# Two nested tests of the routed-expert item loop in the other order

## The edit

On TensorE, ScalarE and VectorE the test `tokens > 0` is no longer the outer one. The test `tokens > P` comes first; `tokens > 0` is asked only in its Else, around the body of one block. The bodies, the semaphores and the loops of SyncE and GpSimd (which keep `tokens > 0` as their only test) are the same. The three parts of the diff are alike:

```diff
--- before.py
+++ after.py
@@ -1153,14 +1153,14 @@
               with pe.Fori(0, (layer * (MOE_ITEMS - DENSE_ITEMS) + DENSE_ITEMS) // 2) as pair:
                 for odd in range(2):
                   tokens = pe.value_load(item[0:1, 2, bass.ds(pair * 2 + odd, 1)], min_val=0, max_val=SEQ)
-                  with pe.If(tokens > 0):
-                      with pe.If(tokens > P):
-                          with pe.If(tokens > P + HD):
-                              work(pair, odd, 2)
-                          with pe.Else():
-                              work(pair, odd, 2, True)
-                          pe.nop()
+                  with pe.If(tokens > P):
+                      with pe.If(tokens > P + HD):
+                          work(pair, odd, 2)
                       with pe.Else():
+                          work(pair, odd, 2, True)
+                      pe.nop()
+                  with pe.Else():
+                      with pe.If(tokens > 0):
                           work(pair, odd, 1)
                       pe.nop()
                   pe.nop()
@@ -1472,14 +1472,14 @@
               with act.Fori(0, (layer * (MOE_ITEMS - DENSE_ITEMS) + DENSE_ITEMS) // 2) as pair:
                 for odd in range(2):
                   tokens = act.value_load(item[0:1, 2, bass.ds(pair * 2 + odd, 1)], min_val=0, max_val=SEQ)
-                  with act.If(tokens > 0):
-                      with act.If(tokens > P):
-                          with act.If(tokens > P + HD):
-                              work(pair, odd, 2)
-                          with act.Else():
-                              work(pair, odd, 2, True)
-                          act.nop()
+                  with act.If(tokens > P):
+                      with act.If(tokens > P + HD):
+                          work(pair, odd, 2)
                       with act.Else():
+                          work(pair, odd, 2, True)
+                      act.nop()
+                  with act.Else():
+                      with act.If(tokens > 0):
                           work(pair, odd, 1)
                       act.nop()
                   act.nop()
@@ -2014,14 +2014,14 @@
               with dve.Fori(0, (layer * (MOE_ITEMS - DENSE_ITEMS) + DENSE_ITEMS) // 2) as pair:
                 for odd in range(2):
                   tokens = dve.value_load(item[0:1, 2, bass.ds(pair * 2 + odd, 1)], min_val=0, max_val=SEQ)
-                  with dve.If(tokens > 0):
-                      with dve.If(tokens > P):
-                          with dve.If(tokens > P + HD):
-                              work(pair, odd, 2)
-                          with dve.Else():
-                              work(pair, odd, 2, True)
-                          dve.nop()
+                  with dve.If(tokens > P):
+                      with dve.If(tokens > P + HD):
+                          work(pair, odd, 2)
                       with dve.Else():
+                          work(pair, odd, 2, True)
+                      dve.nop()
+                  with dve.Else():
+                      with dve.If(tokens > 0):
                           work(pair, odd, 1)
                       dve.nop()
                   dve.nop()
```

## The program it belongs to

```python
def swiglu(h, w1, w3, w2):
    return (jax.nn.silu(h @ w1) * (h @ w3)) @ w2

def reference(x, ...):
    for layer in range(DEPTH):          # DEPTH = 2
        ...                             # mixer, output projection, residual
        h = rms_norm(x, ffn_norm[layer])
        if layer % 2 == 0:
            x = x + swiglu(h, ffn_w1[idx], ffn_w3[idx], ffn_w2[idx])
        else:
            x = x + moe_ffn(h, moe_router[idx], moe_w1[idx], moe_w3[idx], moe_w2[idx])
    return x
```

## The kernel as it stood

| | |
|---|---|
| median of 3 runs | 2375.08 us (2375.01 to 2376.05) |
| the profiled execution | 2376.05 us, span 2373.8 us |
| PE busy | 2081.0 us (88%) |
| DVE busy | 1341.7 us (57%) |
| ACT busy | 1115.6 us (47%) |
| output rows added, L752 | x20, last at 2346.89 us |
| matmuls of small second blocks, L1071 | x352 |

### One profiled run, no edit

The page is one execution under the profiler, slowest core; times in us unless marked ns, Lnnn a source line. Parts: engine busy times, 40 slices in busy tenths (PEclk is TensorE's granted clock), DMA queues, the critical chain, the costliest instruction groups (busy, mean ns, idle before and its releaser), DMA issues.

```text
span 2373.8 us, 29992 instructions
## 1 busy us (share of the span) xinstructions
PE 2081.0 (88%) x10562; PEld 1735.9 (73%) x10563; DVE 1341.7 (57%) x1499; ACT 1115.6 (47%) x1337; POOL 215.0 (9%) x208
## 2 busy tenths in 40 slices
PE   6988996998999399798749899899799897999993
PEld 5975885887888299588738788677678775887883
DVE  4535644544544344655348666687756586656662
ACT  3442424434434333443147555677645575555552
POOL 2132001001000103200110000101000100001000
PEclk9998997999999699889769899999999998999997
DMA  8120037565562831002189876799966598765760
GB/s 185 55 63 1 1 136 272 193 197 161 185 205 71 151 108 48 15 1 72 72 245 367 256 231 221 237 367 305 343 206 213 178 347 283 232 221 176 230 209 15
DMA packets 323091, 419.75 MB, mean 177 GB/s; under 512 B 34308, under 2 KB 286288, under 8 KB 322896
## 3 DMA queue, kind: packets, MB, share of 16 engines
q1 hardware_dynamic: 315888, 404.69, 53.5%
q0 software_dynamic: 7008, 12.65, 2.2%
HBM read 408.80 MB, written 18.97 MB: 180 GB/s over the span
## 4 chain that ended last, share of the span: by engine, by line
PE 82%; DVE 6%; ACT 4%; issue 4%; DMA 2%; POOL 1%; POOLq 0%; ACTq 0%; DVEq 0%; SPq 0%
PE bank L777 20%; PE bank L778 20%; PE bank L779 20%; PE bank L1072 3%; PE bank L1071 3%; PE bank L958 2%; PE bank L1084 2%; PE bank L1085 2%; PE bank L1099 2%; PE bank L1058 1%; PE bank L949 1%; PE bank L881 1%; PE bank L940 1%; PE bank L922 1%; ACT b_f_w_hi L1389 1%
## 5 line engine op out<-in xcount | busy, mean ns | idle before, releaser
L1919 DVE TENSOR_TENSOR b_f_w_lo<-b_f_w,b_f_w_hi 128x2048 fp32r<-128x2048 f32 x224 | 513.1, 2291 | 134.9 <-ACT b_f_w_hi L1389 122.5
L777 PE MATMUL bank<-b_f_w_hi,b_xT_hi 128*128 128x512 f32 x1056 | 432.7, 410 | 69.3 <-issue 39.1
L1389 ACT ACTIVATE b_f_w_hi<-b_f_w 128x2048 fp32r<-128x2048 f32 x224 | 428.4, 1913 | 24.2 <-DMA b_f_w<-in_moe_w_dram 22.6
L779 PE MATMUL bank<-b_f_w_hi,b_xT_lo 128*128 128x512 f32 x1056 | 420.1, 398 | 0.0
L778 PE MATMUL bank<-b_f_w_lo,b_xT_hi 128*128 128x512 f32 x1056 | 420.0, 398 | 0.0
L1915 DVE TENSOR_TENSOR b_f_w_lo<-b_f_w,b_f_w_hi 128x2048 fp32r<-128x2048 f32 x112 | 256.6, 2291 | 286.0 <-ACT b_f_w_hi L1386 286.0
L1386 ACT ACTIVATE b_f_w_hi<-b_f_w 128x2048 fp32r<-128x2048 f32 x112 | 214.4, 1915 | 207.5 <-PE bank L779 114.2
L777 PEld LDWEIGHTS bank<-b_f_w_hi,b_xT_hi 128*128 128x128 f32 x1056 | 203.4, 193 | 118.5 <-issue 43.5
L779 PEld LDWEIGHTS bank<-b_f_w_hi,b_xT_lo 128*128 128x128 f32 x1056 | 203.2, 192 | 44.8
L778 PEld LDWEIGHTS bank<-b_f_w_lo,b_xT_hi 128*128 128x128 f32 x1056 | 204.1, 193 | 40.0
L777 PE MATMUL bank<-b_f_w_hi,b_gT_hi 128*128 128x512 f32 x528 | 210.5, 399 | 0.0
(11 more groups left out here) (354 smaller groups left out, 3089.5 us busy)
## 6 DMA issues: line engine op xcount, KB each, us to landing
b_f_w<-in_moe_w_dram SPq DMA_DIRECT2D x356, 512.0 KB, 5.8
b_f_w<-in_moe_w_dram SPq DMA_DIRECT2D x89, 1024.0 KB, 5.9
b_f_w<-in_ffn_w_dram SPq DMA_DIRECT2D x92, 512.0 KB, 5.0
b_f_w<-in_ffn_w_dram SPq DMA_DIRECT2D x23, 1024.0 KB, 5.0
b_w_raw<-in_w_in_dram SPq DMA_DIRECT2D x6, 1552.0 KB, 6.6
b_wo_raw<-in_w_out_dram SPq DMA_DIRECT2D x8, 1024.0 KB, 7.3
b_w_raw<-in_w_in_dram SPq DMA_DIRECT2D x4, 1560.0 KB, 9.5
b_w_raw<-in_w_in_dram SPq DMA_DIRECT2D x4, 1536.0 KB, 16.3
```

The lines of the kernel that those rows point to most:

```text
L777: mm(dst, ah, bh, start=start, stop=False)
L779: return mm(dst, al, bh, start=False, stop=stop)
L1389: fn(f_w13_hi[:, s, ks].rearrange("p k a n -> p (k a n)"), f_w13[:, s, ks].rearrange("p k a n -> p (k a n)"), ACT.Copy).then_inc(f_hi, 1)
L1919: tt(f_w13_lo[:, s, ks].rearrange(flat), f_w13[:, s, ks].rearrange(flat), f_w13_hi[:, s, ks].bitcast(F32).rearrange(flat), ALU.subtract).t ...
```

## A guess before measuring

The prediction took VectorE's walk over four empty items to set the end. Added jumps of 7.2 to 8 us, less little of 0.4 us saved, gave about +8 us, plus 1 for stalls: 2384 us, range 2377.5 to 2392 us.

## Timing with the edit

The kernel now needs 0.63% more time.

| | before | after |
|---|---|---|
| median | 2375.05 us (2369.70 to 2376.05, 4 runs) | 2387.43 us (2383.24 to 2387.64, 4 runs) |
| ratio, 95% interval | | 1.0063 (1.0044 to 1.0082) |
| span of the profiled execution | 2373.8 us | 2385.1 us |

A forecast was written before the change was run, and what follows sets the result against it.

The forecast's parts named there:

- the end is set by the walk over empty slots: End of item loop: SyncE waits for VectorE's sign at 2367.1 us, after some 25 us skipping four empty items.
- an empty slot gets one more taken jump on three engines: Empty items: after failing the test against P and then 0, each takes one more taken far jump.
- The price of the added jump on VectorE: VectorE's four empty items: each added jump costs 1.8 to 2.0 us, 7.2 to 8 us in all.
- counter-case: Empty items: added jumps as cheap as 0.2 us, added cost under 1 us, kernel 2375.5 us; chance within 0.2%: 0.16.
- the other engines get the same 7 to 8 us and still end earlier: Empty items on the other engines: the same added 7.2 to 8 us as VectorE, but they end earlier.
- The saving on real items, 0.4 us,: Two-block items: one test less, six items at 0.06 us each, 0.4 us, little of it on the path.
- The sum: Whole kernel: about +8 us, plus 1 us for stalls behind a landing; 2384 us, range 2377.5 to 2392 us.

## Afterwards

### Why the outcome was forecast and its mechanism was not

The main cause: once both slots of a pair test `tokens > P` first, TensorE's loop over the empty slots no longer finds any of its code at hand when it comes round again. Its taken branches stall for 3.3 to 7.1 us each in both laps; in the old order only two of the first lap did (4.57 and 4.30 us) and all others took 0.2 us. Its walk over four empty slots takes 49.5 us instead of 15.0, and TensorE becomes the last engine to leave the layer. The new order on TensorE alone gave the whole loss, 2384.3 us beside 2369.4 (ratio 1.0074, 1.0045 to 1.0104); the new order on ScalarE and VectorE alone gave none (ratio 0.9994, 0.9979 to 1.0009).

Step by step:

- **That the end is set by the walk over empty slots** was right. VectorE's sign at 2367.1 us ended SyncE's last long wait. With 8 slots instead of 12, none of them empty, the old order took 2350.5 us beside 2369.4.
- **That an empty slot gets one more taken jump on three engines** was right: the added test runs four times on each.
- **The price of the added jump on VectorE, 1.8 to 2.0 us, was wrong.** An empty slot now makes two jumps. The first, over the two large bodies, still cost 1.7 to 3.5 us; the added one, over the one-block body, cost 0.2 us. The prediction had this price in its counter-case (added jumps as cheap as the exit of the last real item, 0.2 us, and no change in time), and should have given it to VectorE. For VectorE and ScalarE the counter-case is what happened: with these two changed and TensorE in the old order the kernel took no longer. Four times 0.2 us is 0.8 us. VectorE's walk did come out longer, 28.3 against 24.5 us, but with TensorE's order put back it was 25.5 us, and with TensorE alone changed 27.2 us. The growth seems to go with TensorE's stalls, but in the two kernels with one changed slot, where TensorE's walk was short, it was 24.7 and 26.3 us, so one profile each settles little. The engines' fetches may hold each other up; no run isolates that.
- **That the other engines get the same 7 to 8 us and still end earlier was the step that failed.** The prediction priced TensorE by VectorE's jumps. TensorE's own branches in the kernel before took 4.57 and 4.30 us for the two that fetched and 0.21 to 0.25 us for those after them. They say that TensorE's walk was cheap only because its second lap found its code held. A forecast that gave TensorE four more jumps of about 4.3 us would have put it at 15 + 17 = 32 us, about level with VectorE, and no cost; the 49.5 us came from all branches of the second lap missing as well, and the first lap's last one.
- **The saving on real items, 0.4 us,** is below what the runs resolve. With 8 slots, none empty, the new order came out 3.9 us above the old (2354.39 and 2350.53 us), so no gain is seen. A small cost outside the empty slots is likely, and its cause stays open.
- **The sum**, +9 us with a range that held the result, was near by luck: VectorE adds little, and TensorE adds 34.5 us of which 16.6 were hidden behind VectorE, which leaves 17.9 us; the measured losses, by medians and by ratio, are 12.4 and 15 us for the change, and 15 and 17.5 us for TensorE's part alone.

How the held code is lost: three landing places (the heads of the two slots and the loop's end) were held; four, with one slot's Else among them, were held too, whichever slot it was (second lap at 0.2 us a branch, time as before); five, with both, were not, and then the branches that the change doesn't touch missed too, the branch back with 4.97 us instead of 0.24. TensorE's walk fetched 5 blocks of 16 KB in the old order, 5 and 7 with one slot changed, and 9 in each lap with both, again in the kernel with TensorE alone changed. The loop's end, which TensorE had reached at the last real item, was found again after seven newer blocks (first slot changed, 0.2 us in the second lap) and not after eight (both changed, 3.4 us at the end of the first lap). That is how a store behaves that holds a fixed number of blocks, eight by this count, and gives up the oldest. That it is this, rather than another rule of placement, is argued from the pattern; nothing but these layouts was varied, and which queue is TensorE's is read from the times of its packets.

The Trainium skill ("Runtime: NRT & Kernel Launch", section "Instruction fetch mechanics") states that TensorE's instruction memory is 128 KiB, a FIFO refilled in blocks of 16 KiB. An estimate from that page's figures is 8 blocks, as many as the count above. The trace agrees on the block: 18 instruction packets carried 0.29 MB. The same section states that a taken branch whose target isn't in the current window of two pages forces a fetch that it has to wait for. Here the measurement decides: with the first slot changed TensorE's second lap took four jumps between four places at 0.2 us each and fetched nothing, after a first lap that had fetched 7 blocks, so more than two of them were kept.

### What to carry to other kernels

Read the sequencer's branches of every engine that walks a loop, and compare the first lap with the later ones: a later lap can be cheap only because its code happens to be held, and one more landing place in each unrolled copy can lose it all at once. A change of control flow should be priced by which places the emptiest path visits, not by counting tests; keep that path to one test and one jump for each slot. Where slots may be empty at the end, the engine that leaves the loop last sets the time, so bound the loop by the real number of items if the program allows it: with 8 slots, none of them empty for this input, this kernel took 0.9% less, but a fixed 8 wouldn't serve every input.

### What the runs showed of the hardware that was not expected

- Over the empty slots a taken branch of TensorE cost 0.21 to 0.25 us where its target was held and 3.2 to 7.1 us where it was not; on VectorE a jump over the two large bodies cost 1.7 to 3.5 us and one over the one-block body 0.2 us.
- The loss of held code is abrupt: one changed slot in the pair cost nothing measurable (ratios 1.0002 and 1.0006), both cost 0.74% on TensorE alone.
- The kernel before varied by 0.6% from run to run (2361.64 to 2375.62 us), so an execution that reaches the last item 9 us sooner than another says nothing of a change by itself.
